# A kernel in three phases on eight cores: new orders for the own-column block and the second phase, and the last two LayerNorms kept on features with their residuals added by VectorE

**Trace summary.** One profiled execution on the slowest core, in us unless ns is written; L12 is line 12 of the kernel. 1 busy time (PEld: TensorE's weight loads), 2 busy tenths in 40 slices (PEclk: granted clock), 3 DMA queues, 4 the chain that ended last, 5 costly groups with the idle time before them and its releaser, 6 DMA issues. The chain is left out here.

```text
span 816.5 us, 19414 instructions; the slowest of 8 cores (810.5 to 816.5 us)
## 1 busy us (share of the span) xinstructions
PE 697.7 (85%) x8267; PEld 541.4 (66%) x8267; DVE 493.8 (60%) x976; ACT 304.3 (37%) x596; POOL 107.2 (13%) x118
## 2 busy tenths in 40 slices
PE   5587989999999999977977696979886849999992
PEld 2265777777777777653664374656654839999992
DVE  5684667777777777555524436252253767885556
ACT  4213234343434434343422122332244416664430
POOL 0301100000000000000101221011000005771000
PEclk9996999999999999997979757686797959999997
DMA  8711020201010104240036000300006956977700
GB/s 255 202 36 33 24 56 3 56 4 58 3 58 2 32 3 109 78 133 10 2 91 144 4 2 3 110 2 1 7 1 189 244 189 183 281 259 249 267 1 29
DMA packets 40764, 69.62 MB, mean 85 GB/s; under 512 B 4084, under 2 KB 30772, under 8 KB 40680
## 3 DMA queue, kind: packets, MB, share of 16 engines
q1 hardware_dynamic: 40020, 68.06, 28.3%
q10 hardware_dynamic: 660, 0.34, 0.1%
HBM read 62.03 MB, written 1.25 MB: 77 GB/s over the span
## 5 line engine op out<-in xcount | busy, mean ns | idle before, releaser
L1711 PE MATMUL c_b<-c_xT,c_w_hi 128*128 128x288 f32 x320 | 83.6, 355 | 2.3 <-DVE c_xT L1839 1.2
L993 ACT ACTIVATE k_work<-e_R 128x256 f32<-128x256 f32 (+5 forms) x109 | 44.5, 421 | 101.1 <-PE e_R L794 60.8
L1712 PE MATMUL c_b<-c_xT,c_w_lo 128*128 128x144 f32 x320 | 75.4, 236 | 0.0
L1711 PEld LDWEIGHTS c_b<-c_xT,c_w_hi 128*128 128x128 f32 x320 | 63.3, 198 | 2.8 <-issue 2.8
L1712 PEld LDWEIGHTS c_b<-c_xT,c_w_lo 128*128 128x128 f32 x320 | 64.3, 201 | 0.0
L1711 PE MATMUL c_b<-c_hid,c_w_hi 128*128 128x288 f32 x256 | 62.6, 340 | 1.7 <-POOL c_hid L1915 1.7
L686 PE MATMUL e_wide<-e_wh,e_hT_hi 128*128 128x480 f32 (+1 forms) x216 | 57.0, 407 | 7.7 <-ACT e_wh L993 5.5
L686 PE MATMUL e_wide<-e_wl,e_hT_hi 128*128 128x480 f32 (+1 forms) x216 | 56.6, 405 | 6.1 <-DVE e_wl L637 5.3
L794 PEld LDWEIGHTS e_R<-k_work 64*64 64x64 f32 x1792 | 43.9, 137 | 26.0 <-issue 15.5
L794 PE MATMUL e_R<-k_work 64*64 64x64 f32 x1792 | 54.2, 227 | 8.1 <-DVE k_work L1365 6.6
L1712 PE MATMUL c_b<-c_hid,c_w_lo 128*128 128x144 f32 x256 | 58.8, 230 | 0.0
(11 more groups left out here) (412 smaller groups left out, 1430.6 us busy)
## 6 DMA issues: line engine op xcount, KB each, us to landing
k_work<-w_up SPq DMA_DIRECT2D x6, 1024.0 KB, 11.7
k_work<-w_down SPq DMA_DIRECT2D x6, 1024.0 KB, 6.1
k_work<-w_all SPq DMA_DIRECT2D x5, 960.0 KB, 13.9
e_own_raw<-w_own SPq DMA_DIRECT2D x4, 1024.0 KB, 7.1
k_front<-w_up SPq DMA_DIRECT2D x3, 1024.0 KB, 6.8
k_rows<-w_up SPq DMA_DIRECT2D x3, 1024.0 KB, 6.8
k_ln<-w_down SPq DMA_DIRECT2D x3, 1024.0 KB, 6.4
k_cT<-w_down SPq DMA_DIRECT2D x3, 1024.0 KB, 6.1
```

The costliest lines, as they stand in the source:

```text
L993: copy = lambda out, in_, **more: act.activation(out, in_, ACT.Copy, **more)
L1711: pe.matmul(bank[:, 0:2 * MINE], hi, x_.rearrange("p a n -> p (a n)"), start=first, stop=False, skip_group_check=True)
L1712: return pe.matmul(bank[:, 0:MINE], lo, x_[:, 0, :], start=False, stop=last, skip_group_check=True)
```

**Starting point.**

| | before |
|---|---|
| time, median of 3 runs | 819.55 us (817.58 to 819.75) |
| the profiled execution's own time | 818.25 us |
| its span (slowest core, core 5) | 816.5 us |
| spans of the eight cores | 810.5 to 816.5 us |
| busy: PE, VectorE, ScalarE, GpSimd | 85%, 60%, 37%, 13% |
| granted TensorE clock, mean | 0.884 |
| PE clock in 40 slices, tenths | 9996999999999999997979757686797959999997 |

**Reference program.**

```python
hp = _layernorm(jnp.concatenate([meta, x_prompt], axis=1), ln_in_g, ln_in_b)
hs = _layernorm(x_sample, ln_in_g, ln_in_b)
...
pr, pm, last = _project(hp, zeros, w_in[l], mu_shift[l])
o_rw, s_fin = _rwkv7(pr, zeros, *rw)
...
hp = _post(hp, _merge(o_rw, o_at, mla_out_g[l], w_out[l]), *post)

def _layernorm(x, g, b):
    mu = jnp.mean(xf, -1, keepdims=True)
    var = jnp.mean(jnp.square(xf - mu), -1, keepdims=True)
    return ((xf - mu) * lax.rsqrt(var + LN_EPS) * g + b).astype(x.dtype)

def _post(x, mix, ln1_g, ln1_b, w_up, w_down, ln2_g, ln2_b):
    h = _layernorm(DEEPNORM_ALPHA * x + mix, ln1_g, ln1_b)
    f = jnp.einsum('blf,fd->bld', jnp.square(jax.nn.relu(jnp.einsum('bld,df->blf', h, w_up))), w_down)
    return _layernorm(DEEPNORM_ALPHA * h + f, ln2_g, ln2_b)
```

**Modification.** Four things. (1) The last iteration of phase one has its own list of steps: own-column parts alternate with the Newton slots, the low halves are made in steps of their own, and only the third product of a half waits for them. (2) The list of phase two has a new order. (3) While block OWN is turned, ScalarE keeps a transposed copy of its rows; the sample's rows are loaded into it transposed from scratch memory at the start of phase two, by eight DMAs with single elements. (4) In phase three both LayerNorms stay on features: VectorE adds residual and both sums of a bank, TensorE adds up the features by a product with a matrix of 1/1024, ScalarE squares, VectorE takes the root for all 144 rows in all partitions, and gain and bias are per-partition scalars that ScalarE and VectorE apply. The turns back to rows and the third turn fall away, as do the loads of the four rows of gains and biases to all partitions (now one small load), and the output is stored transposed.

```diff
 
+def last_iteration():
+
+    i, m = OWN - 1, OWN
+    part = lambda *vs: [("project_own", OWN if v < 3 or 6 <= v < 9 else SMP, v) for v in vs]
+    slot = lambda v: [("newton", i, v)]
+    at = lambda *names: [(name, m, None) for name in names]
+    own = lambda *names: [(name, i, None) for name in names]
+    scan = lambda name, c: [(name, i, c)]
+    split = lambda name, v: [(name, v, None)]
+    steps = own("grams") + part(0) + slot(0) + split("split_own_lo", 0) + part(1) + slot(1) + at("latent") + part(3) + slot(2)
+    steps += split("split_own_lo", 1) + part(4) + slot(3) + at("shift") + part(2) + slot(4) + at("lora", "key_squares")
+    steps += split("split_own", 2) + part(5) + slot(5) + at("turn_latent", "turn_lora", "shift_v") + split("split_own", 3) + part(6)
+    steps += slot(6) + at("lora_up", "key_norm") + part(7) + slot(7) + at("keys") + part(9) + slot(8) + at("decay")
+    steps += split("split_own_lo", 2) + part(10) + slot(9) + at("decay_out") + own("through") + slot(10) + at("products")
+    steps += split("split_own_lo", 3) + scan("scan_z", 0) + part(8) + scan("scan_sa", 0) + at("turn_b") + scan("scan_s", 0)
+    return steps + part(11) + scan("scan_z", 1) + at("turn_kt") + scan("scan_sa", 1) + scan("scan_s", 1)
+
...
 
-    def own_parts(*vs):
-        return [("project_own", OWN if v < 3 or 6 <= v < 9 else SMP, v) for v in vs]
-
-    own_columns = {0: own_parts(0), 1: own_parts(1), 2: own_parts(2) + [("split_own", 2, None)],
...
         if 0 <= f <= OWN:
             steps.append(("project", f, v))
...
     steps += turn(1) + ln(2)
     early = set(steps)
-    for i in range(-1, OWN):
+    for i in range(-1, OWN - 1):
         steps += [s for s in prefix_iteration(i) if s not in early]
...
     slot = lambda v: [("newton", OWN, v)]
     steps = own("spread", "grams") + head(("values_up_a", 0)) + slot(0) + head(("values_up_b", 0)) + slot(1)
-    steps += head(("kn_a", 0)) + own("q_norm") + slot(2) + head(("kn_b", 0)) + slot(3) + own("queries") + slot(4)
-    steps += smp("q_norm") + own("turn_queries", "shift_own") + slot(5) + smp("queries") + slot(6) + head(("score", 0)) + slot(7)
-    steps += own("rt") + smp("shift_own", "turn_queries") + slot(8) + own("grams_q", "bonus") + slot(9) + smp("shift", "absorb") + slot(10)
-    steps += own("through", "gate")
-    steps += head(("scan_z", 0), ("weights", 0), ("scan_sa", 0), ("scan_s", 0)) + smp("latent", "lora", "key_squares", "shift_v")
-    steps += head(("score", 1)) + smp("turn_latent", "turn_lora") + head(("scan_z", 1)) + smp("key_norm", "lora_up", "keys") + head(("scan_sa", 1), ("scan_s", 1))
-    steps += smp("score_s") + head(("weights", 1)) + smp("decay", "decay_out", "products") + head(("values_up", 1)) + own("mean")
+    steps += head(("kn_a", 0)) + own("q_norm") + slot(2) + own("queries") + slot(3) + head(("kn_b", 0)) + slot(4)
+    steps += own("turn_queries") + smp("q_norm") + own("shift_own") + slot(5) + smp("queries") + own("rt") + slot(6)
+    steps += head(("score", 0)) + slot(7) + own("grams_q", "bonus") + slot(8) + smp("shift_own", "turn_queries") + slot(9)
+    steps += own("through") + smp("shift") + slot(10) + smp("latent", "lora", "key_squares")
+    steps += own("gate") + head(("scan_z", 0), ("weights", 0), ("scan_sa", 0)) + smp("turn_latent", "turn_lora") + head(("scan_s", 0))
+    steps += smp("shift_v", "key_norm") + head(("score", 1), ("scan_z", 1)) + smp("absorb") + head(("scan_sa", 1)) + smp("lora_up")
+    steps += head(("scan_s", 1)) + smp("keys", "score_s") + head(("weights", 1)) + smp("decay", "decay_out", "products")
+    steps += head(("values_up", 1)) + own("mean")
     steps += smp("weights_s") + head(("kn", 1)) + smp("context_s")
     steps += own("variance") + smp("turn_kt", "turn_b") + head(("score", 2), ("values", 0)) + smp("grams", "values_s")
-    steps += newton(SMP, 0, head(("score", 3))) + own("gate_out") + newton(SMP, 1, head(("weights", 2)), smp("rt"))
+    steps += newton(SMP, 0, head(("score", 3)), own("gate_out")) + newton(SMP, 1, head(("weights", 2)), smp("rt"))
     steps += smp("grams_q", "gate") + head(("kn", 2)) + newton(SMP, 2, smp("through"), head(("weights", 3))) + smp("bonus")
     steps += head(("values_up", 2), ("score", 4)) + [("scan_z", SMP, 0)] + head(("values", 1)) + [("scan_sa", SMP, 0), ("scan_s", SMP, 0)]
     steps += head(("score", 5), ("weights", 4)) + smp("mean") + head(("kn", 3), ("weights", 5)) + smp("variance")
     steps += head(("score", 6), ("values", 2)) + smp("gate_out") + head(("score", 7), ("weights", 6), ("values_up", 3), ("weights", 7))
     return steps + head(("values", 3)) + own("merge", "finish")
+
+
+def transposed_rows(K):
+
+    return K["h"][:, :].rearrange("p (k n) -> p k n", k=KD)
 
...
                     half, part = v // 6, v % 3
                     if part == 0:
+                        pe.wait_ge(S("own_hi"), 2 * half + 2)
+                        PJ.fill(pe, (u, "own", half))
+                    if part == 2:
                         pe.wait_ge(S("own_lo"), 2 * half + 2)
-                        PJ.fill(pe, (u, "own", half))
                     last = project(PJ.bank((u, "own", half)), P if u == OWN else DEC_T + 1, hT if u == OWN else hTs,
                                    (own_hi, own_lo), part, slice(W * half, W * half + W))
                     if part == 2:
-                        PJ.filled(last)
...
                         to, src = (slice(0, DEC_T), slice(SMP_ROW, SMP_ROW + DEC_T)) if u == 0 else (slice(DEC_T, DEC_T + 1), slice(P - 1, P))
                         copy(hTs[0][:, ks, to], bank[:, :, src])
-                    copy(hT[0][:, ks, 0:rows_in(u)], bank[:, :, 0:rows_in(u)]).then_inc(S("h_hi"), 1)
+                    last = copy(hT[0][:, ks, 0:rows_in(u)], bank[:, :, 0:rows_in(u)])
...
                         begin_masks()
                         wait_weights(dve)
...
                     for j in range(2 * N_CH):
                         load_w(j)
+            if late:
+                for k in range(KD):
+                    sp.dma_start(transposed_rows(K)[:, k, P:MINE], io["h_sample"][:, P * k:P * k + P].rearrange("t p -> p t"),
...
                     PJ.wait_filled(sp, (OWN, "p", 0))
                     load_own(0)
                     load_own(1)
-                if s == "split_own" and u >= 2:
-                    sp.wait_ge(S("own_lo"), u - 1)
-                    load_own(u)
                 if s == "shift" and u < SMP:
                     shift(u)
+                if s == "shift" and u == OWN and not late:
+                    for j in range(2):
+                        sp.wait_ge(S("own_lo"), j + 1)
...
         total, act_out = ([carve(MINE) for _ in range(3)] for _ in range(2))
         back = carve(KD * MINE).rearrange("p (k n) -> p k n", k=KD)
-        g = {"ln1_g": carve(D), "ln1_b": carve(D), "ln2_g": K["x1"][:, :], "ln2_b": carve(D)}
+        var, rstd, root_t = (carve(MINE) for _ in range(3))
+        mean_w, partial = carve(P), [carve(MINE) for _ in range(2)]
...
 
         @block.sync
         def _(sp):
-            sp.dma_start(h_s[:, :], io["h_sample"]).then_inc(S("rows_landed"), 16)
-            def load_row(n):
-                sp.dma_start(g[n][:, :], bcast(io[n][0])).then_inc(S(f"{n[0:3]}_landed"), 16)
-
-            load_row("ln1_g")
-            load_row("ln1_b")
+            sp.dma_start(norms[:, :, :], io["norms"]).then_inc(S("norms_landed"), 16)
             for q in range(EARLY, WEIGHTS):
                 if q >= RAW:
                     sp.wait_ge(S("w_lo"), q - RAW + 1)
                 sp.dma_start(shaped(raw[q % RAW], q), source(io, q)).then_inc(S(f"w_landed{q % RAW}"), 16)
-                if q == RAW - 1:
-                    load_row("ln2_g")
-                    load_row("ln2_b")
-            sp.wait_ge(S("y_ready"), 1)
-            sp.dma_start(io["o_y"][0:P, :], h[:, :]).then_inc(io["stored"]("y"), 16)
-            sp.wait_ge(S("y_ready"), 2)
-            sp.dma_start(io["o_y"][P:MINE, :], h_s[:, :]).then_inc(io["stored"]("y"), 16)
+            rows = io["o_y"].rearrange("(k p) n -> p k n", p=P)
+            for half in range(2):
+                ks = slice(4 * half, 4 * half + 4)
+                sp.wait_ge(S("y_on_vector"), half + 1)
+                sp.wait_ge(S("y_on_scalar"), half + 1)
+                sp.dma_start(rows[:, ks, :], back[:, ks, :]).then_inc(io["stored"]("y"), 16)
...
                 hi, lo = (shaped(w[q % SPLIT], q) for w in (w_hi, w_lo))
                 for k in range(KD):
...
+                        pe.wait_ge(S("h1_lo"), k // 4 + 1)
                     last = product(bank, hi[:, k, P * m:P * m + P], lo[:, k, P * m:P * m + P], x_[:, k], k == 0, k == KD - 1)
                 J.filled(last)
-                return last
-
-            def turn_back(name, half):
-
-                if name == "down":
-                    pe.wait_ge(S("down_summed"), 4 * half + 4)
-                else:
-                    for m in range(4):
```

(191 more changed lines are left out.)

23 lines of the change are left out of this document (12 added, 11 removed).

**Outcome.** Slower: a run takes 0.83% more time than it did.

| | before | after |
|---|---|---|
| time, median | 819.66 us | 825.14 us |
| ratio to before | | 1.0083, 95% interval 1.0063 to 1.0103 |
| the profiled execution's own time | 818.25 us | 831.94 us |
| its spans by core | 810.5 to 816.5 us | 815.8 to 830.1 us |

The kernel became 0.8% slower, where 799.5 us was forecast. The medians include a few disturbed executions, the ratios don't. The profiled execution of the changed kernel took 831.94 us, 6.8 us above the median, so its phases show more of the loss than a usual execution has; its eight cores differ by 14 us, and that spread is itself a clue.

What follows compares the result with a forecast made beforehand. It took the late phase to be held by a LayerNorm on VectorE with nothing beside it, and earlier parts by TensorE's waits. Gains of 10 + 1 + 2.5 + 4.5 + 3 = 21 us, less 1, gave 799.5 us, range 790 to 811.

Steps and rivals of the forecast that it cites:

- strongest way to the other side: Phase two: 16,384 single-element loads queued ahead delay the sample's shifted rows and weights 30 us, about 830 us; slower: 0.07.
- first LayerNorm: Phase three, before the MLP: the new chain takes 10 us until the first four features are ready, saving 10 us.
- `w_out` products: Phase three, last projection: without the eight transposes ahead of it, about 1 us more is saved.
- last LayerNorm: End of the kernel: the new chain and its store take about 15 us instead of 17.5, saving 2.5 us.
- own-column block: End of phase one, 357 to 376 us: TensorE waits for low halves only its third part needs; 4 to 5 us saved.
- order of phase two: Phase two, 440 to 480 us: the new order fills perhaps 3 us of TensorE's idle time.
- copies: Whole kernel: extra copies take 1 us off the summed gains.

**Why the prediction was wrong.**

**The main cause.** The change loads the 16 sample rows transposed, as eight DMAs of 2048 elements of 4 bytes each, at the start of phase two (attention and recurrence for the own and the sample rows), ahead of its next urgent transfer. They hold the sync engine's issue queue for 26 to 40 us in the profiled execution; the sample's shifted rows come 25 us later than before on the slowest core, VectorE and all that follows it wait for 0.6 to 17.9 us, and phase two grows from 207.3 to 219.7 us in the mean of the cores. With these loads moved behind the shifted rows, and nothing else changed, the kernel took 818.4 us (0.9985 of before) instead of 825.1 us (1.0083 of before); put alone into the old kernel they made it 830.4 us (1.0143 of before). So these loads are why the kernel became slower. They are not the larger part of the miss: of the 25.6 us between the forecast of 799.5 us and the 825.1 us measured, the loads are 6.8 us, and 18.9 us are gains that didn't come even without the loads' delay.

**The step that failed for the sign: the element loads stood in the sum at nothing, and as a rival at 0.07.** The prediction named just this as its strongest way to the other side, priced it at 30 us of delay and 830 us, and gave all slower outcomes 0.07. Its mechanism was right and its size near: 25 us of delay on the slowest core, and 825.1 us in the median, 831.9 us in the profiled execution. The issue queue of the kernel before would have shown the slack: the last of phase two's loads ends at 436.7 us, the shifted rows are issued at 450.6 and used at 463.3. About 14 us of queue were free, plus 10 us until the rows are needed (an estimate: 12.7 us less the transfer itself), and 16,384 elements had to fit in there. What was not known was the price of an element; the measured one is 1.6 to 2.4 ns of queue for each (26 to 40 us for 16,384). With 24 us of room that price had to be under 1.5 ns for the loads to be free. A chance of 0.07 claimed knowledge of it that no row gave.

**The first LayerNorm, forecast to save 10 us: 7.5 us in the gap, part of it given back.** From the last product of `w_out` to the first of `w_up` (the first matrix of the MLP) the time fell from 20.6 to 13.1 us on the slowest core. The mis-sized terms: centring, squares and partial sums, each in two halves, took 3.7 us in their chain (669.5 to 673.2 us) where three passes at 0.7 to 0.8 us were put down, and of them the two partial sums take 1.12 us each; the last sum on TensorE, at half clock, took 0.9 us where 0.35 was put down. The root, nine passes, took 3.0 us, as forecast. Then the first products stop after four features until the other half is there, and TensorE's clock, which fell to half in the gap in both kernels, is back at full 7.0 us after the first product instead of 5.6 us (10.0 us on six cores with the loads moved). From the last product of `w_out` to the return of the full clock the saving is 6.1 us in the changed kernel on the slowest core (26.2 against 20.1 us) and 3.4 us on seven cores with the change of phase three alone (26.2 against 22.8 us). The clock stood in no term of the sum. The Trainium skill, "TensorE: Matmul & The Clock Gate", section "HAM oscillation — how this bites in real kernels", describes a wait that lets the clock fall, so that the work behind it starts cold; the traces agree, with a granted clock of 0.50 for the first 10 us behind a 13 us LayerNorm. A kernel with spare products in the LayerNorm kept TensorE's clock at 1.00 until about 2 us after the last of them, lost it there or in the next gap, and had it back at the same 22.8 us.

**The `w_out` products, forecast 1 us shorter without the turns:** 18.5 us before, 19.2 us after on the slowest core (18.7 to 19.9 us on the others), 18.5 to 18.6 us on seven cores with the change of phase three alone. The turns went, but the sums on TensorE came in their place.

**The last LayerNorm, forecast to save 2.5 us: it costs 1.5 us.** The time from the last product to the end of the span went from 16.4 to 17.9 us. The eight sums took 2.02 us before, as ScalarE had copied half of each; with the residual on VectorE they are sixteen passes in 4.5 us, and 2.8 us of them lie behind the last product. That was not in the sum as a term of the end. The root on 144 columns takes 3.0 us, about 1.8 us on two columns before, and the partial sums add 2.2 us.

**The own-column block, forecast 4 to 5 us: 1 us.** This is the last iteration of phase one, whose new list lets only the third product of a half wait for the low halves of its weights. TensorE did work more where that wait had been, 15.85 of 19 us from 357 to 376 against 12.31. But the new list also makes the last low half 17.5 us later, so that the wait came back there: 4.1 us in one wait before, 0.4 and 3.1 us in two after. What was missed is that the wait was moved, not removed. After, and before, the end of phase one (windows of the slowest core: stretch, length, busy us of PE, PEld, DVE, ACT, POOL, granted clock, DMA share, GB/s):

```profile
396.00:415.80 19.80, 13.84 (x140) 10.04 (x140) 6.63 (x11) 3.98 (x8) 0.00 (x0) 0.71 0.00 1
```

```profile
396.00:417.00 21.00, 17.66 (x271) 11.89 (x260) 6.72 (x14) 7.37 (x16) 0.05 (x1) 0.98 0.01 2
```

Gained from 357 to 376, lost again from 396 to 416, at a granted clock of 0.71 where it was 0.98. With the old list in the kernel that has the loads moved, phase two started 1.0 us later in the mean of the cores and the kernel took the same time (817.9 against 818.4 us).

**The order of phase two, forecast 3 us: nothing.** With the loads moved, the old and the new list took 817.6 and 818.4 us, and 208.2 and 208.7 us of phase two. Idle time of an engine was counted as if a new order could fill it; the prediction itself said that each slot waits for its inversion. Whether that was the limit was not tested.

So 21 us of gains were added up (20 with 1 us off for copies), and with the loads out of the way the kernel was 0.15% faster than before, 1.2 us, and not 2.5%: in the mean of the cores phase three is 2.3 us shorter, phase one 0.7 us shorter and phase two 1.5 us longer. The loads ahead of the shifted rows then cost 6.8 us more.

**What to carry to other kernels.**

A transfer moved to a "free" place is paid in the issuing engine's queue: look at that queue in the trace for the next transfer that somebody waits for, and count the elements, not the bytes; 64 KB in elements of 4 bytes cost 20 to 40 us of queue here, and the same load behind the urgent one held nobody up. When a rival is named and its price per unit is unknown, work out the price at which it starts to hurt, and let the chances say how little is known of it. Idle windows are not savings: a wait taken out of one window can come back in a later one, as that for the low halves did. Of the four places where idle time was counted as gain, the first LayerNorm gave 3 to 6 us up to the return of the clock, the own-column block at most 1 us, and the other two none.

**What the runs showed of the hardware.**

- One DMA of 2048 elements of 4 bytes, from scratch memory to 128 partitions, took 2.7 to 6.8 us to issue (median 4.9) on the slowest core, and the same eight took 26 to 40 us in all on different cores of one execution, 24 to 32 us at the same place in the old kernel, and 23 to 30 us when they start 15 us later in the changed one. The small DMA behind them is slowed too: the issue of two loads took 3.58 instead of 1.57 us.
- A sum by VectorE of four strided blocks of 144 columns takes 1.12 us, against 0.75 us for an elementwise pass over the same 576 columns and 0.68 us for ScalarE's squares.
- The clock fell in a gap of 2.1 us behind 4.7 us of uninterrupted spare products, or within 0.2 us of its end, on seven cores, although TensorE had been at full clock for the 12 us before. On the eighth core it fell after 2.0 us without products that followed 1.2 us of them, and was at its lower level for 6.8 us of uninterrupted products from there.
